# A stack of transformer blocks on one core: the matmul of each norm goes into the first panel, and ScalarE converts weights behind the work of the panel just done

## What was changed

Three things are moved, and none is added or taken away. In `panel` the norm's matmul, which stood in the middle of the high part, now stands between the high part and the low part, and `project` gives it to the first panel instead of the second. On ScalarE `norm_scale` comes ahead of the first conversion of its stage. And in the FFN, a0 and gate ScalarE converts the next panel but one behind the Silu, the copies of `halves` or the Sigmoid instead of ahead of them.

```diff
--- before.py
+++ after.py
@@ -558,17 +558,12 @@
                         squares(m, j)
 
             def ffn(f, m):
-                for s in range(2):
-                    conv(PAN[f"up{f}"] + s + 2)
-                    if s == 0:
-                        norm_scale(m)
-                    act.wait_ge(sgin_ready, FT * f + s + 1)
-                    af(sq[:, s, :], sq[:, s, :], ACT.Silu).then_inc(sg_ready, 1)
-                with act.Fori(0, FT // 2 - 1) as i:
+                norm_scale(m)
+                with act.Fori(0, FT // 2) as i:
                     for s in range(2):
-                        conv(PAN[f"up{f}"] + s + 4, i)
-                        act.wait_ge(sgin_ready, i * 2 + (FT * f + s + 3))
+                        act.wait_ge(sgin_ready, i * 2 + (FT * f + s + 1))
                         af(sq[:, s, :], sq[:, s, :], ACT.Silu).then_inc(sg_ready, 1)
+                        conv(PAN[f"up{f}"] + s + 2, i)
                 residual(PAN[f"down{f}"], 3, m + 1)
 
             act.wait_ge(consts_ready, 2)
@@ -726,12 +721,11 @@
                 act.wait_ge(prod_ready, hd + 1)
                 af(ao_hi[:, hd, :], un[:, hd % 2, :], ACT.Copy).then_inc(aohi_ready, 1)
 
+            norm_scale(2)
             for t in range(4):
                 act.wait_ge(panel_done, PAN["a0"] + t + 1)
+                halves(0, t)
                 conv(PAN["a0"] + t + 2)
-                if t == 0:
-                    norm_scale(2)
-                halves(0, t)
             conv(PAN["a0"] + 6)
             for c in range(TT):
                 values(0, c)
@@ -789,10 +783,9 @@
             ffn(1, 3)
 
 
+            norm_scale(TWIN)
             for t in range(4):
                 conv(PAN["rx"] + t + 2)
-                if t == 0:
-                    norm_scale(TWIN)
 
             with act.Fori(0, KC // 2) as i:
                 for s in range(2):
@@ -843,15 +836,14 @@
             residual(PAN["rg_out"], 1, 5)
             ffn(2, 5)
 
+            norm_scale(6)
             for q in range(4):
-                if PAN["gate"] + q + 2 < PAN["end"]:
-                    conv(PAN["gate"] + q + 2)
-                if q == 0:
-                    norm_scale(6)
                 for c in range(2):
                     j = 2 * q + c
                     act.wait_ge(pin_ready, j + 1)
                     af(sgate[:, j, :], sgate[:, j, :], ACT.Sigmoid).then_inc(sgate_ready, 1)
+                if PAN["gate"] + q + 2 < PAN["end"]:
+                    conv(PAN["gate"] + q + 2)
             for j in range(KC):
                 act.wait_ge(h_ready, KC * 7 + j + 1)
                 squares(7, j)
@@ -1330,13 +1322,13 @@
                 if first:
                     pe.wait_ge(group_free, at(g + 1, i, gstep))
                 for n, k in enumerate(ks):
-                    if m is not None and n == nk // 2:
-                        norm(m)
                     if inputs is not None:
                         pe.wait_ge(inputs[0], inputs[1] + k + 1)
                     for c in range(2):
                         mm(pair(g)[c][:], w[0][:, n, c * P:(c + 1) * P], x_hi[:, k, :], first and n == 0, False)
                         mm(pair(g)[c][:], w[0][:, n, c * P:(c + 1) * P], x_lo[:, k, :], False, False)
+                if m is not None:
+                    norm(m)
                 pe.wait_ge(lo_ready, at(p + 1, i, pstep))
                 for c in range(2):
                     for n, k in enumerate(ks):
@@ -1349,8 +1341,8 @@
                 first = 0
                 if m is not None:
                     first = 2
-                    panel(PAN[name], GRP[name], x_hi, x_lo, inputs=(u_ready, KC * m))
-                    panel(PAN[name] + 1, GRP[name] + 1, x_hi, x_lo, m=m)
+                    panel(PAN[name], GRP[name], x_hi, x_lo, inputs=(u_ready, KC * m), m=m)
+                    panel(PAN[name] + 1, GRP[name] + 1, x_hi, x_lo)
                 if n - first <= 2:
                     for t in range(first, n):
                         panel(PAN[name] + t, GRP[name] + t, x_hi, x_lo)
```

## What the kernel has to compute

```python
def rmsnorm(x, gain):
    xf = x.astype(jnp.float32)
    y = xf * lax.rsqrt(jnp.mean(xf * xf, axis=-1, keepdims=True) + NORM_EPS)
    return (y * gain.astype(jnp.float32)).astype(x.dtype)
...
def swiglu_ffn(u, w_in, w_down):
    gate, up = jnp.split(u @ w_in, 2, axis=-1)
    return (jax.nn.silu(gate) * up) @ w_down
...
    for layer in range(DEPTH):
        u = rmsnorm(h, norm_mix[layer])
        ...
        h = h + mix
        h = h + swiglu_ffn(rmsnorm(h, norm_ffn[layer]), ffn_w_in[layer], ffn_w_down[layer])
```

## Where the time went without the edit

| | |
|---|---|
| time, median of 3 runs | 2334.2 us (2325.77 to 2334.28) |
| profiled execution: its time, its span | 2325.77 us, 2323.7 us |
| PE busy | 2197.9 us (95%), 9850 matmuls |
| DVE, POOL, ACT busy | 1347.1 us (58%), 963.5 us (41%), 826.6 us (36%) |
| `w_lo` on POOL | 187 x 4642 ns |
| `w_hi` on ACT | 187 x 1912 ns |
| matmul of 128 x 512, `u_hi` by `w_hi` | 1952 x 395 ns |
| chain that ended last | PE 74%, DVE 14%, issue 7%, ACT 3%, POOL 2% |

### Its profile

How to read it: one execution, slowest core, us unless ns; L and a number is a source line. 1 busy time by engine, 2 the same in 40 slices (tenths; PEclk the granted TensorE clock), 3 DMA queues, 4 the chain that set the end, 5 groups by cost and what they waited for, 6 DMA issues and landing times.

```text
span 2323.7 us, 25795 instructions
## 1 busy us (share of the span) xinstructions
PE 2197.9 (95%) x9850; PEld 1818.9 (78%) x9850; DVE 1347.1 (58%) x1382; ACT 826.6 (36%) x1025; POOL 963.5 (41%) x273
## 2 busy tenths in 40 slices
PE   7998889999999999999999999979999799999996
PEld 5877768888888777878888888768787588888885
DVE  7319966666533446555666633686567676664335
ACT  4536644222222343453322223312555432222232
POOL 3356534444444323225443444434443343443443
PEclk9999989999999999999999999989999899999998
DMA  4220102222233221113222232212231223222231
GB/s 159 93 91 19 37 19 91 90 100 98 91 109 117 73 73 58 70 55 120 98 93 105 90 109 96 103 54 93 89 109 72 72 92 107 90 91 107 103 108 52
DMA packets 30197, 203.14 MB, mean 87 GB/s; under 512 B 3252, under 2 KB 3508, under 8 KB 6200
## 3 DMA queue, kind: packets, MB, share of 16 engines
q1 hardware_dynamic: 30136, 202.29, 24.7%
HBM read 200.18 MB, written 2.10 MB: 87 GB/s over the span
## 4 chain that ended last, share of the span: by engine, by line
PE 74%; DVE 14%; issue 7%; ACT 3%; POOL 2%; DVEq 0%; ACTq 0%; POOLq 0%
PE bank L1317 73%; DVE aqk L1077 2%; DVE m_hi L1281 2%; POOL w_lo L440 2%; DVE zl L1005 1%; ACT L501 1%; DVE x L1206 1%; DVE x L1200 1%; DVE zl L1004 1%; DVE rot L1076 1%; DVE un L1075 0%; DVE h L1216 0%; ACT rot L501 0%; DVE scores L1016 0%; ACT s_a L501 0%
## 5 line engine op out<-in xcount | busy, mean ns | idle before, releaser
L440 POOL TENSOR_TENSOR w_lo<-raw,w_hi 128x2048 fp32r<-128x2048 f32 x187 | 868.0, 4642 | 1278.7 <-ACT w_hi L501 1278.7
L1317 PE MATMUL bank<-u_hi,w_hi 128*128 128x512 f32 x1952 | 771.5, 395 | 41.9 <-DVE u_lo L876 15.9
L1317 PE MATMUL bank<-u_lo,w_hi 128*128 128x512 f32 x1952 | 765.4, 392 | 0.0
L501 ACT ACTIVATE w_hi<-raw 128x2048 fp32r<-128x2048 f32 x187 | 357.5, 1912 | 796.0 <-PE bank L1317 791.5
L1317 PE MATMUL bank<-u_hi,w_lo 128*128 128x512 f32 x1952 | 469.7, 389 | 0.0
L1317 PEld LDWEIGHTS bank<-u_hi,w_hi 128*128 128x128 f32 x1952 | 370.6, 190 | 125.9 <-issue 30.4
L1317 PEld LDWEIGHTS bank<-u_lo,w_hi 128*128 128x128 f32 x1952 | 370.5, 190 | 77.6 <-issue 1.2
L1317 PEld LDWEIGHTS bank<-u_hi,w_lo 128*128 128x128 f32 x1952 | 366.4, 188 | 76.1
L924 DVE TENSOR_TENSOR un<-un,sq 128x512 f32<-128x512 f32 x66 | 296.9, 4499 | 75.8 <-ACT sq L501 75.8
L1317 PE MATMUL bank<-act_hi,w_hi 128*128 128x512 f32 x528 | 205.4, 389 | 0.0
L1317 PE MATMUL bank<-act_lo,w_hi 128*128 128x512 f32 x528 | 205.4, 389 | 0.0
(11 more groups left out here) (235 smaller groups left out, 2351.2 us busy)
## 6 DMA issues: line engine op xcount, KB each, us to landing
raw<-wall SPq DMA_DIRECT2D x187, 1024.0 KB, 4.8
h<-x_t SPq DMA_DIRECT2D x4, 512.0 KB, 7.5
out_t<-h SPq DMA_DIRECT2D x2, 512.0 KB, 2.8
out_t<-h SPq DMA_DIRECT2D x4, 256.0 KB, 3.0
lmask_f<-lmask_in SPq DMA_DIRECT2D x1, 512.0 KB
cs<-cs_in SPq DMA_DIRECT2D x1, 512.0 KB, 4.2
pf<-p_t SPq DMA_DIRECT2D x1, 512.0 KB, 3.5
amask<-amask_in SPq DMA_DIRECT2D x1, 256.0 KB
```

The source lines that it names most:

```text
L440: nc.gpsimd.tensor_tensor(w_lo[:, s, :], raw[:, s, :], w_hi[:, s, :].bitcast(F32), ALU.subtract).then_inc(lo_ready, 1)
L501: return nc.scalar.activation(out, in_, func, **k)
L1317: return nc.tensor.matmul(out, lhsT, rhs, start=start, stop=stop, skip_group_check=True)
```

## Timing with the edit

The edit cost 1.2% of the run time.

The changed kernel took 2358.15 us (median, 2349.43 to 2369.46) against 2330.99 us of the kernel before: a ratio of 1.0124, 95% interval 1.0086 to 1.0163, or some 29 us more. The profiled executions differ by 31.0 us (spans of 2354.7 and 2323.7 us).

What follows compares the result with a forecast made beforehand. The prediction took TensorE to bound the kernel where the change acts. Its terms, 19 + 2 - 2 + 4 = +23, less 2 for what else the earlier rstd may free, gave 2355 us, range 2341 to 2366.

Steps and rivals of the forecast that it cites:

- The stand, 5 x 3.8 us in the up projections, a0 and gate: In three FFNs, a0 and gate TensorE meets the normaliser's matmul before its sum is ready, standing 3.8 us each: 19 us.
- At the first projection, f, no stand was expected: At f the moved norm was counted as 0, as an estimate.
- What holds the add: At ffn0 the sum of squares ends only at 392.45, after TensorE's 388.67, as GpSimd's w_lo runs beside it from 386.50.
- The clock behind the stands, +4 us: Behind five new stands, about seven matmuls at 0.63 us instead of 0.39, 1.7 us each: 8 us, half counted, +4.
- At rx, +2 us: At rx sums end 5.5 us late, against a 1.97 us bank wait, VectorE starting 2 us earlier, one more w_lo: +2.
- At the first token panels, -2 us: With halves first, rotate may finish before w_lo, sparing TensorE's 4.58 us bank wait: -4 half of the time, so -2.
- That the conversion put behind the Silu moves no end: ScalarE's conversion behind the Silu is needed a whole panel later, so it stays hidden beside TensorE and moves no end.
- what the earlier root may free: Across the kernel, the earlier reciprocal root (rstd) may free something else: 2 us taken off the sum.

## Looking back

### Why the prediction was right, and which terms were off

**The main cause.** The change moves the norm's matmul, which sums the squares over the partitions, to a place that TensorE reaches before VectorE has the squares added up. TensorE stands there with nothing to do for 3.62 us at each of five projections (up0, a0, up1, up2, gate) and 5.33 us at rx, 23.4 us together, and in most places its clock then falls to the lower level, 1.2 GHz, which costs some 2 us more. The sums are late because GpSimd's subtraction `w_lo` for the next weight panel runs beside them. With ScalarE's last two squares put ahead of the conversion that starts this subtraction, the adds took 1.48 us instead of 5.43, the stands were gone, and the kernel was as fast as before the change (2327.96 us, ratio 0.9994, 0.9982 to 1.0007).

**The stand, 5 x 3.8 us in the up projections, a0 and gate: right.** The prediction read it from the kernel before, as the end of the second add less the start of the last third of the first panel's matmuls (the low part). The trace after shows 3.62 us, five times. At the first projection, f, no stand was expected and none came.

**What holds the add: right, and shown.** An add of two SBUF tiles of 128x512 took 0.69 us alone, and 4.6 to 5.1 us when it began in the first half microsecond of GpSimd's `w_lo`. The Trainium skill, "SBUF — State Buffer", section "SBUF: two separate sides", has VectorE and GpSimd take turns at one pair of ports, for a whole instruction, where VectorE has two SBUF inputs and GpSimd reads SBUF. The traces agree: in the changed kernel the first of two adds at ffn0 ran from 387.82 to 392.45, `w_lo` from 387.35 to 391.90. In the kernel before, rotate's multiplication that reads a PSUM bank began at 782.55, 1.18 us after a `w_lo`, and took its 0.69 us; its next one, of two SBUF tiles, took 3.38 us.

**The clock behind the stands, +4 us: right in kind, the term was mis-sized.** The prediction took 1.7 us each with even odds. By the same matmul looked up in both traces ahead of a norm and behind it, the changed kernel fell back 3.90 us at up0, the one stand behind which the clock stayed at its upper level. The other four cost 2.3, 2.5, 2.5 and 1.6 us more, 8.9 us together: four in five, and more each. Filled with matmuls that nobody reads, the stands left the granted clock at 1.00 at all five, and the kernel took 2350.01 us instead of 2358.15 (ratios of 1.0094 and 1.0124, whose intervals overlap). The Trainium skill, "TensorE: Matmul & The Clock Gate", section "What's actually happening", lets a clock gate choose between 2.4 and 1.2 GHz by how busy TensorE was of late, which agrees.

**At rx, +2 us: mis-sized.** The prediction set against the stand a wait for the banks of 1.97 us soon after. It also let VectorE's long work behind the reciprocal root begin 2 us earlier, with one more `w_lo` falling on it. The changed kernel fell back 4.1 us there. TensorE lost 8.4 us at first, 5.33 by the stand and the rest at the lower clock, and made up 4.3 us at two waits that vanished, the one of 1.97 us and one of 2.00 us for `w_hi`. What is left is VectorE's. Its work began no earlier, counted from where each kernel was ahead of the norm, but 0.1 us later, as the norm's four matmuls took 3.78 us at the lower clock instead of 1.88. And one more `w_lo` came, as foreseen: beside it the last of six multiply-adds took 5.16 us instead of 0.74. The six in the kernel before, then in the changed one with that `w_lo`:

```profile
1492.22 4.32 DVE L1206 SCALAR_TENSOR_TENSOR x<-xpad,vecs,x 128x512 f32<-128x512 f32 x6
...
1506.16 8.72 DVE L1198 SCALAR_TENSOR_TENSOR x<-xpad,vecs,x 128x512 f32<-128x512 f32 x6
1509.73 4.60 POOL L440 TENSOR_TENSOR w_lo<-raw,w_hi 128x2048 fp32r<-128x2048 f32 x1 [4.36 <-ACT w_hi L501]
```

**At the first token panels, -2 us: it didn't come.** ScalarE's conversion behind the halves was to spare TensorE a wait of 4.58 us, with even odds. The other side came: rotate's last add began 0.03 us after `w_lo` and fell under it, and the wait stayed at 4.22 us.

```profile
805.60 4.52 POOL L440 TENSOR_TENSOR w_lo<-raw,w_hi 128x2048 fp32r<-128x2048 f32 x1 [6.28 <-ACT w_hi L501]
805.63 5.03 DVE L1069 TENSOR_TENSOR aqk<-un,rot 128x512 f32<-128x512 f32 x1
...
810.78 0.50 PE L1309 MATMUL bank<-w_hi,u_hi 128*128 128x512 f32 x1 [4.22 <-DVEq L1072]
```

With ScalarE's order changed alone the same collision moved into the first panels of a0 and made a new wait of 3.65 us; that kernel took 2333.99 us (ratio 1.0017, 1.0004 to 1.0030). The prediction didn't ask what the new order does without the early norm.

**That the conversion put behind the Silu moves no end: right.** It ends the collision of VectorE's product of Silu and up with `w_lo`: 66 of them take 0.69 us each instead of 4.50 (before, then after).

```profile
L924 DVE TENSOR_TENSOR un<-un,sq 128x512 f32<-128x512 f32 x66 | 296.9, 4499 | 75.8 <-ACT sq L501 75.8
L916 DVE TENSOR_TENSOR un<-un,sq 128x512 f32<-128x512 f32 x66 | 45.7, 693 | 9.8 <-ACT sq L501 3.0
```

So VectorE is busy 250 us less, and the time is 29 us more: TensorE never waited for that product.

**The sum.** A rise of 21 us was forecast, from the 2334.2 us that the kernel before had taken until then; measured were 27.2 us by the medians, from 2330.99 (some 29 by the ratio). That the forecast of 2355 us lies only 3 us from the 2358.15 measured is in part luck, as the lower base hides 3.2 of the 6.2 us that are missing. In the profiled executions, 31.0 us apart, the terms came out so: the five stands 19.5 us (5 x 3.90) instead of 19, the clock behind them 8.9 instead of 4, rx 4.1 instead of 2, the token panels nothing instead of -2, and all else -1.5 where -2 was written off for what the earlier root may free. No run ties these 1.5 us to the root: 3.1 us came back in the attention, where the changed kernel's execution had 10.2 us less at the lower clock.

### What to carry to other kernels

A reduction that one engine must wait for is to be dated in the trace by its last input and not by its first, and by what other engines run beside the one that makes it: here an add of 0.69 us ended 4 us late because of a weight subtraction that nobody needed yet. Before an instruction is moved ahead in an in-order queue, subtract its new place from the end of what it reads; and if the difference can't be made zero, count more than the wait: here four of five stands of 3.62 us cost another 1.6 to 2.5 us in TensorE's clock. Busy time taken off an engine that isn't waited for (250 us of VectorE's) says nothing on the end.

### What the runs showed of the hardware that wasn't expected

The same stand of 3.62 us left the clock at its upper level at one norm and brought it to 1.2 GHz at four others, in one execution; no run shows what decides it. The changed kernel's times go with its mean granted clock: about 2350 us at 0.972 and 0.973, 2356 and 2357 at 0.967 and 0.968, and 2366 to 2369 at 0.962 to 0.964. Whether the stands' price is what differs between its executions isn't shown, as only one of them was traced, and the clock differs elsewhere too: one stretch of the attention, with the same matmuls and no new wait, took 51.7 us in the profiled executions of three of the six kernels, with 10.2 us at the lower clock, and some 58.3 us in those of the other three, with 23.9. With the stands filled with work the four times lay between 2345.14 and 2352.63 us.

An add that began a tenth of a microsecond after GpSimd's subtraction was held for the whole of it: with ScalarE's order changed alone `w_lo` began at 765.76 and rotate's add, at 765.87, took 4.97 us. The order of two short ScalarE instructions decides on which side of that edge it falls.
